# A slot table's filler stored in stage 1 instead of stage 2, and the zeros of the blanks in a buffer of their own

### Which function is being tuned?

```python
mod = silu(c) @ w_ada + b_ada                    # six parts; the last four are needed late
h = rmsnorm(x, norm1_w) * (1 + sc1) + sh1
b_gate, c_gate, h_conv, q, k, v, g, z, u_a, u_b = split(h @ w_in)
log_a = log_sigmoid(z @ w_gk + b_gk) / 16        # per head: the first product of stage 2
o, S = gla(q, k, v, log_a, state)                # four heads
x = x + g1 * mixer_output
# experts: rows grouped by expert, padded to blocks of 128
tok_buf = full((P,), T).at[dest].set(stok)       # filler: the blank row T, weight 0
w_buf = zeros((P,)).at[dest].set(sw)
hpad = concat([h, zeros((1, D))])                # the blank row is zero
routed = zeros((T + 1, D)).at[tok_buf].add(expert_output * w_buf)
```

### Which lines change?

The tile `fill`, its two GpSimd instructions and its five stores into the slot table move from stage 2 to GpSimd's block of stage 1, where GpSimd waits for the stores to land before its block ends. The tile `zero` gets a buffer of its own in place of a part of `once`. The semaphore `blanks` goes, and with it SyncE's wait at the start of stage 2. GpSimd no longer waits for the stores of zeros ahead of its loop over the heads, but after it.

```diff
--- before.py
+++ after.py
@@ -228,6 +228,9 @@
         slab = [sb(f"slab{i}", [P, KD, P]) for i in range(R)]
         csig = sb("csig", [P, (NB + 1) * KD])
         sqj = sb("sqj", [P, D])
+        fill = sb("fill", [B_, B_, 2])
+        fill_ready, fill_out = sem("fill_ready"), sem("fill_out")
+        ROWS = range(0, E * CAP + 1, P)
         ss, rt, rc = (sb(n, [P, NTT]) for n in ("ss1", "rt1", "rc1"))
 
         const0, const = sem("f_const0"), sem("f_const")
@@ -253,6 +256,13 @@
             pool.wait_ge(const0, 1)
             pool.affine_select(out=g.ident[:], in_=g.ident[:], compare_op=ALU.not_equal, fill=1.0, base=0,
                                pattern=[[-1, P]], channel_multiplier=1).then_inc(const, 1)
+            pool.memset(fill[:, :, 1], 0.0).then_inc(fill_ready, 1)
+            pool.iota(fill[:, :, 0], pattern=[[1, B_]], base=T, channel_multiplier=0, allow_small_or_imprecise_dtypes=True).then_inc(fill_ready, 1)
+            pool.wait_ge(fill_ready, 2)
+            for lo in ROWS:
+                n = min(P, E * CAP + 1 - lo)
+                pool.dma_start(g.tok_d[lo:lo + n, :], fill[0:n].rearrange("p s o -> p (s o)")).then_inc(fill_out, 16)
+            pool.wait_ge(fill_out, 16 * len(ROWS))
 
         @blk.sync
         def _(sp):
@@ -465,8 +475,7 @@
         seqm = sb("seqm", [TS, NB])
 
         once = Region(nc, st, "once", D)
-        zero = once.tile("zero", 0, [D // 2])
-        fill = once.tile("fill", D // 2, [B_, 2])
+        zero = sb("zero", [P, D // 2])
         wa = once.tile("wa", 0, [KD, P])
         w_ada = a["w_ada"][0].rearrange("(k p) f -> p k f", p=P)
         ada_in, ada_mm, mod2 = sem("wa_in"), sem("wa_mm"), sem("mod2")
@@ -474,9 +483,6 @@
         NADA = len(ADA)
         zero_ready, pad_zero = sem("zero_ready"), sem("pad_zero")
         blank = [g.h2_d[T:TPAD], g.acc_d[0][T:TPAD], g.acc_d[1]]
-        fill_ready, fill_out = sem("fill_ready"), sem("fill_out")
-        blanks = sem("blanks")
-        ROWS = range(0, E * CAP + 1, P)
 
         consts0 = sem("c2_0")
         consts = sem("c2")
@@ -536,21 +542,12 @@
             pool.affine_select(out=seqm[:], in_=seqm[:], compare_op=ALU.is_ge, fill=0.0, base=LS - 1,
                                pattern=[[LS, NB]], channel_multiplier=-1).then_inc(consts, 1)
 
-            pool.memset(zero, 0.0).then_inc(zero_ready, 1)
+            pool.memset(zero[:], 0.0).then_inc(zero_ready, 1)
             pool.wait_ge(zero_ready, 1)
             for rows in blank:
                 halves = rows.rearrange("b (c d) -> (b c) d", c=2)
-                src = zero.unsqueeze(1).to_broadcast([P, halves.shape[0] // P, D // 2])
+                src = zero[:].unsqueeze(1).to_broadcast([P, halves.shape[0] // P, D // 2])
                 pool.dma_start(halves.rearrange("(p r) d -> p r d", p=P), src).then_inc(pad_zero, 16)
-            pool.memset(fill[:, :, 1], 0.0).then_inc(fill_ready, 1)
-            pool.iota(fill[:, :, 0], pattern=[[1, B_]], base=T, channel_multiplier=0, allow_small_or_imprecise_dtypes=True).then_inc(fill_ready, 1)
-            pool.wait_ge(fill_ready, 2)
-            for lo in ROWS:
-                n = min(P, E * CAP + 1 - lo)
-                pool.dma_start(g.tok_d[lo:lo + n, :], fill[0:n].rearrange("p s o -> p (s o)")).then_inc(fill_out, 16)
-            pool.wait_ge(pad_zero, 16 * len(blank))
-            pool.wait_ge(fill_out, 16 * len(ROWS))
-            pool.sem_inc(blanks, 1)
             with pool.Fori(0, HEADS) as h:
                 pool.wait_ge(free[0], h * 6 + 7)
                 pool.dma_start(g.yc_d[bass.ds(h * 2, 2)].rearrange("k p t -> p k t"), ycT).then_inc(yc_out, 16)
@@ -565,6 +562,7 @@
                 pool.wait_ge(yc_out, h * 16 + 16)
                 pool.wait_ge(og_out, h * 16 + 16)
                 pool.sem_inc(kept, 1)
+            pool.wait_ge(pad_zero, 16 * len(blank))
 
         @blk.sync
         def _(sp):
@@ -577,7 +575,6 @@
                 sp.sem_inc(wr_go, 1)
                 sp.dma_start(wr[n % 2][:], w_in[:, :, bass.ds(col, P)]).then_inc(wr_in[n % 2], 16)
 
-            sp.wait_ge(blanks, 1)
             with sp.Fori(0, HEADS) as h:
                 modulation(h, 0)
                 if True:
```

### Where does the old version spend its time?

The page is one execution under the profiler, slowest core; times in us unless marked ns, Lnnn a source line. Parts: engine busy times, 40 slices in busy tenths (PEclk is TensorE's granted clock), DMA queues, the critical chain, the costliest instruction groups (busy, mean ns, idle before and its releaser), DMA issues.

```text
span 2754.8 us, 40363 instructions
## 1 busy us (share of the span) xinstructions
PE 2480.0 (90%) x13490; PEld 2200.8 (80%) x13491; DVE 1300.9 (47%) x1711; ACT 978.7 (36%) x1125; POOL 451.7 (16%) x342
## 2 busy tenths in 40 slices
PE   7499979989989994999999988999989899999970
PEld 7399879879979994999999866788878777888860
DVE  3222242242333224112225775776677776756737
ACT  2130021021013002112114332766677675656632
POOL 0100000000000000000000254233333333323314
PEclk7589989989999997999999989999999999999995
DMA  7341244324125114324324452999899999997965
GB/s 190 127 93 24 47 94 64 46 89 85 34 78 105 23 35 139 48 62 102 52 46 165 149 192 76 308 314 294 269 330 332 343 344 309 301 267 218 331 184 203
DMA packets 230248, 448.53 MB, mean 163 GB/s; under 512 B 18300, under 2 KB 155789, under 8 KB 213440
## 3 DMA queue, kind: packets, MB, share of 16 engines
q1 hardware_dynamic: 193008, 334.28, 40.4%
q0 software_dynamic: 35904, 108.29, 15.4%
q10 hardware_dynamic: 1232, 4.46, 0.4%
HBM read 372.95 MB, written 90.29 MB: 168 GB/s over the span
## 4 chain that ended last, share of the span: by engine, by line
PE 39%; DVE 7%; DMA 7%; issue 5%; ACT 2%; POOL 0%; ACTq 0%; SPq 0%; DVEq 0%; POOLq 0%
PE acc L1401 13%; DMA raw<-we_up 5%; PE side L1510 5%; PE side L1512 5%; PE side L1511 5%; PE acc L1510 2%; PE acc L1512 2%; PE acc L1511 2%; PE acc L1505 2%; PE acc L1437 2%; DVE wgul L2082 1%; DMA xb<-og_d 1%; ACT wguh L1727 1%; PE acc L1534 1%; DVE ya L2188 1%
## 5 line engine op out<-in xcount | busy, mean ns | idle before, releaser
L2082 DVE TENSOR_TENSOR wgul<-raw,wguh 128x1536 fp32r<-128x1536 f32 (+1 forms) x192 | 295.7, 1577 | 44.7 <-ACT wguh L1727 40.9
L1727 ACT ACTIVATE wguh<-raw 128x1536 fp32r<-128x1536 f32 (+1 forms) x192 | 244.0, 1338 | 54.4 <-DMA raw<-we_up 50.9
L1342 POOL DMA_INDIRECT acc_d<-ys,idx x97 | 191.4, 1974 | 354.3 <-ACT ys L1764 341.4
L1510 PE MATMUL side<-wguh,xe1l 128*128 (+1 forms) x424 | 177.2, 418 | 12.4 <-issue 12.4
L1333 POOL DMA_INDIRECT xg<-h_d,idx x97 | 123.9, 1278 | 321.6 <-PE acc L1505 307.3
L611 PE MATMUL acc<-h_hi,wi0hi 128*128 128x384 f32 (+1 forms) x480 | 176.2, 367 | 0.0
L1510 PE MATMUL side<-wguh,xe0l 128*128 (+1 forms) x416 | 172.4, 415 | 0.7 <-DVE wgul L2082 0.7
L1512 PE MATMUL side<-wguh,xe1h 128*128 (+1 forms) x424 | 167.9, 396 | 0.0
L1511 PE MATMUL side<-wgul,xe1h 128*128 (+1 forms) x424 | 167.5, 395 | 0.0
L789 ACT ACTIVATE hT<-side 128x256 f32<-128x256 f32 (+1 forms) x36 | 13.4, 372 | 433.5 <-PE side L682 385.7
L611 PE MATMUL acc<-h_lo,wi0hi 128*128 128x384 f32 (+1 forms) x480 | 167.0, 348 | 0.0
(11 more groups left out here) (401 smaller groups left out, 5867.0 us busy)
## 6 DMA issues: line engine op xcount, KB each, us to landing
raw<-we_gate SPq DMA_DIRECT2D x64, 1024.0 KB, 9.5
raw<-we_up SPq DMA_DIRECT2D x64, 1024.0 KB, 12.9
rawd<-we_down SPq DMA_DIRECT2D x64, 1024.0 KB, 7.5
win<-w_in SPq DMA_DIRECT2D x50, 512.0 KB, 8.5
wa<-w_ada SPq DMA_DIRECT2D x32, 512.0 KB, 8.9
slab<-w_ada SPq DMA_DIRECT2D x16, 512.0 KB, 5.3
wr<-w_in SPq DMA_DIRECT2D x16, 512.0 KB, 7.2
ya<-acc_d SPq DMA_DIRECT2D x16, 512.0 KB, 9.5
```

Source lines behind the costliest of these rows:

```text
L1342: pool.indirect_dma_start(out=g.acc_d[u], out_offset=bass.IndirectOffsetOnAxis(ap=g.idx[:, b:b + 1], axis=0), in_=ys[u], in_offset=None, c ...
L1510: M(out, x[1], w[0], start=first, stop=False)
L1727: A(wgu[0][:, 1 - p, :, lo:hi, :], src[:, :, lo:hi, :], ACT.Copy).then_inc(gu_hi, 1)
L2082: V.tensor_tensor(wgu[1][:, 1 - p, :, lo:hi, :], src[:, :, lo:hi, :], wgu[0][:, 1 - p, :, lo:hi, :].bitcast(F32), ALU.subtract).then_inc(g ...
```

### What were the times without the change?

| what | value |
|---|---|
| median of 3 runs | 2760.47 us |
| lowest and highest | 2759.24 and 2764.24 us |
| profiled execution, span | 2754.8 us |
| TensorE busy (matmul) | 2480.0 us, 90% of the span |
| VectorE, ScalarE, GpSimd busy | 47%, 36%, 16% |
| DMA moved | 448.53 MB, 163 GB/s on average |

### Faster or slower?

Run time went down by 0.64%.

The changed kernel takes 2741.62 us (median of four runs, 2739.41 to 2749.42) against 2761.36 us for the kernel before in the same comparison: 19.7 us less by the medians. The ratio estimated over all runs is 0.9936 with a 95% interval of 0.9917 to 0.9954, which is 12.7 to 22.9 us less (the two medians alone give 0.9929). The profiled execution spans 2737.8 us, 17.0 us less than before; it is the fastest of the four (2739.41 us).

The account below looks back on a forecast made before the run. The prediction took TensorE's idle wait at the start of stage 2, for loads SyncE issued late, to set the end: 2760.5 - 24.9 us, with contention and clock about cancelling, gives 2736 us, range 2728 to 2744.

Parts of the forecast that it names:

- the idle 30.82 us: Start of stage 2: TensorE's 30.82 us wait before head 0's first product was taken to lie on the path setting the end.
- The term of 24.9 us for the earlier issue: Start of stage 2: SyncE issues its first load when the stage opens, about 106.98 instead of 131.87 us, 24.9 us earlier.
- The time from there to the product: Head 0, issue of wa to first product: 4.1 us before, expected to hold, so the product starts near 111 us.
- contention and clock about cancelling: Start of stage 2: 0 to 5 us lost to shared loads against up to some 5 us back from TensorE's clock.
- the later loads of head 0 having slack: Head 0: the first two blocks' weights are already on chip, so later loads have slack; 0 to 5 us allowed.
- 0 to 5 us for all contention: Allowance for zeros running beside head 0's weights and filler stores beside stage 1's input loads: 0 to 5 us.
- a gap of about 6 us barely lose it: TensorE before head 0's first product: a gap of about 6 us may barely lose the clock, worth up to some 5 us.
- The rival named for no gain: Zeros' 17.2 us and filler's 14.7 us delay loads by as much as the wait: about 2760 us; 0.05 within 0.2%.

### Why the prediction held in its direction and missed in one term

The main cause of the measured gain is that SyncE no longer waits for the stores of zeros before its first loads of stage 2. It issues the first of these loads at 108.39 instead of 131.87 us, and the first product of head 0 starts at 113.46 instead of 135.98 us, 22.5 us earlier. Two runs separate it from the filler's move. Moving the filler alone, with SyncE still waiting for the zeros, took 2758.13 us against 2760.5 (ratio 0.9991, 0.9982 to 1.0001). Giving the zeros their own memory and dropping the wait, with the filler left in stage 2, took 2740.67 us (ratio 0.9924), as much off as the whole change.

Point by point, against a forecast of 2736 us (2728 to 2744) and a measured 2741.62 us. A slab below is a 512 KB piece of `w_ada` that goes into the one buffer `wa`; head 0 uses its first before its first block of products, and the next ones between the blocks.

- That the idle 30.82 us lay on the path that sets the end was right. The lead of 16.7 us that the changed kernel has at the third slab's product is 17.0 us at the end of its span; in between it reads 20.2 us at the end of stage 2 and 17.4 us at the last load of expert gate weights, stretches that also scatter between executions. The medians differ by 19.7 us (interval 12.7 to 22.9); the interval holds the traces' 17.0 us as well, so that 19.7 us lies nearer to the forecast is no merit of the sum.
- The term of 24.9 us for the earlier issue measured 23.5 us (131.87 - 108.39), because stage 2 opened 1.05 us later and SyncE's first load followed 0.36 us after that. The time from there to the product was taken over as 4.1 us and measured 5.1 us (113.46 - 108.39). The zeros do not explain that second difference alone: with the zeros stored late it was still 4.8 us, and what causes it stays open.
- The step that failed is "contention and clock about cancelling", which rested on the later loads of head 0 having slack because two blocks of weights were already on chip. The blocks' weights had slack; the second slab did not. There is one buffer `wa`, so the second slab can be asked for only after the first is used, at 121.13 us, and TensorE wants it 13 us later, at 134.18. Before, it landed 3.9 us after its issue; beside the zeros it took 15.9 us. That cost 2.94 us of waiting, and the clock behind it: the second slab's product started at 157.12 us before, with no wait, and could have started at 134.18 us (137.12 - 2.94), a lead of 22.9 us; it did start at 137.12, a lead of 20.0 us; and the third slab's product started at 153.99 instead of 170.70, a lead of 16.7 us. So the delay of one slab cost 6.2 us, of which 3.3 us are work at the lower clock. The forecast had allowed 0 to 5 us for all contention and set as much against it.
- The clock gave next to nothing back. The forecast let a gap of about 6 us barely lose it, worth up to some 5 us; the gap was 7.25 us, and the products behind it ran at 0.50 for 10.2 us (113.46 to 123.7) where before it was 11.5 us (135.98 to 147.5). From the first product to the point where the second slab's product could start took 20.7 instead of 21.1 us, so 0.4 us came back. The trace of the kernel before already held a shorter gap that cost the clock: TensorE waits 2.92 us for head 0's fourth slab, and the granted clock is 1.00 from 184 to 188 us and 0.56 from 188 to 192 us.
- The rival named for no gain, zeros and filler holding up the loads by as much as the wait did, was right in that the zeros hold up a load, and far too large: 6.2 us for the zeros and perhaps 1 us for the filler instead of 25. The 14.7 us that the filler took to land before were mostly time behind the zeros: issued from 114.72 us on, behind the 17.2 us store, its stores landed only after that one had. Stored in stage 1, four of its five stores landed in about 2.2 us and the fifth in 5.4 us.

That the zeros made the slab late is shown by a run that stored them only from 217 us on and changed nothing else: the slab, issued at almost the same moment (121.31 us), landed in 4.1 us, TensorE did not wait, the granted clock stayed at 1.00, the third slab's product came at 148.44 instead of 153.99 us, 5.6 us earlier, and the kernel took 2734.34 us, near the forecast that had allowed for no net loss.

How the two streams shared the DMA engines is seen from 125 to 131 us, the middle of the slab's flight: 529 packets of zeros with 2.16 MB, and 520 packets of SyncE's queue with 0.27 MB. The Trainium skill, page "DMA: Bandwidth & Descriptors", section "Queues, rings and completion order", states that a DMA engine takes turns between the queues it has work for, a packet at a time. This trace agrees there: equal packets (a ratio of 1.02), but 8.0 times the bytes on the side with the larger packets. Turn-taking alone does not account for the end of the flight: from 135 to 137.1 us the DMA engines were busy 0.35 of the time, and the slab was still not there. What held its last part is not shown.

The second gap is 2.9 us with TensorE idle at the full clock of 2.4 GHz; in the window behind it the granted clock is 0.54 and then 0.50, the level of 1.2 GHz, until 144 us. The Trainium skill, page "TensorE: Matmul & The Clock Gate", section "HAM oscillation — how this bites in real kernels", states that a wait for a DMA can drop TensorE's clock, so that the work behind the wait starts at the lower rate. This trace agrees, with 3.3 us lost on top of a 2.94 us wait, and the clock stayed at 1.00 in the run where the wait was gone.

What stays open is the filler's price in stage 1. In the three traces with the filler there, ScalarE's first squaring of x starts at 9.25, 9.66 and 9.74 us and stage 2 opens at 108.03, 110.20 and 108.53; in the two without it, at 8.34 and 8.48 us, and 106.98 and 107.68. That suggests about 1 us for the first loads of stage 1 (in one of the three, that with the zeros stored late, the squaring waited for the instruction before it and not for x), but the opening of stage 2 scatters by as much, and the timed runs with and without it (2741.62 and 2740.67 us) do not tell them apart.

### What carries over to other kernels?

When two buffers share memory only because both are short-lived, look at who must wait for the first one's last reader: here a store nobody needed for hundreds of microseconds held every load of the next stage. When such a wait is taken away, the work that it kept apart runs together, so list the loads that have a single buffer and a short time between issue and use; they are the ones a bulk store will delay, and on TensorE a short wait can be paid again in clock, as the 2.94 us here were with 3.3 us. A bulk store that is needed late need not go out at the first moment at which it can: here, with it moved behind the loads with little slack, TensorE's 2.94 us of waiting went away and the kernel took 2734.34 instead of 2741.62 us.

### What did the runs show of the hardware that was not expected?

- A 512 KB load in packets of about 0.5 KB (0.56 MB in 1116) took 3.9 to 4.1 us with no store beside it and 15.9 us beside a 4.9 MB store in packets of about 4 KB (4.83 MB in 1203), on another queue.
- A TensorE gap of 2.9 us out of full clock was followed by about 6.9 us at about half clock (137.1 to 144 us), so that its whole cost was a little over twice its length (6.2 us). In the kernel before, a gap of 2.92 us at head 0's fourth slab was followed by a granted clock of 0.56 and 0.59 in the windows from 188 to 196 us.
